# An encoder layer on eight cores: earlier first loads, two stage seams without a barrier, and a rearranged last stage

### Which function is being tuned?

```python
def hybrid_layer(x, ...):                       # d_model 1024, 8 heads x 64, d_rnn 512, d_ff 4096
    xn = rms_norm(x, g_pre_mix)
    q, k, v, u, g_rnn, g_a, g_b = split(xn @ w_in)
    o = stick_breaking_attention(q, k_all, v_all)      # strictly causal, no softmax
    y_a = o @ w_a_out
    uc, conv_new = causal_conv(u, conv_past, w_conv, b_conv)
    hseq, h_last = rg_lru(uc, h_past, w_r, b_r, w_i, b_i, lam)
    y_b = (hseq * gelu(g_rnn)) @ w_b_out
    mix = (sigmoid(g_a) * y_a + sigmoid(g_b) * y_b) @ w_o
    x = x + rms_norm(mix, g_post_mix)
    hf = square(relu(rms_norm(x, g_pre_ffn) @ w_up))
    x = x + rms_norm(hf @ w_down, g_post_ffn)
    return x, k, v, conv_new, h_last
```

### What was edited?

- The sample and first prompt rows and the first eight weight pieces are issued before the constants are built; the constants live in a region that is free then. The recurrent gates' weights are issued behind all projection weights. The load of the second prompt chunk waits for the last projection weight.
- The barrier between first stage and attention is replaced by waits of each engine; attention's rotating buffers lie in one tensor `work` that holds the projection weights before. The first six key loads wait only for the last projection and the last key and value writes; the state stores come behind them.
- The barrier between merge and feed-forward part is gone, and the last row transposes run between the first up groups. Chunks are 512, 512, 384, 384, 384 rows in both stages.
- The last two feed-forward passes alternate by chunk and share one accumulation in PSUM; the last norm and residual follow each chunk. The residual rows come back in five buffers, and rows are stored from the sums' own memory.

```diff
-        pool_setup()
         sync_setup()
-        act_setup()
-        dve_setup()
-        all_engines_wait_for_all()
+        sync_first_rows()
+        pool_first_weights()
+        pool_setup()
+        act_setup()
+        dve_setup()
+        all_engines_wait_for_all(but=(d_gT, d_w1[0], *d_xT))
         sync_stage1()
...
             for s in range(-3, NCH):
                 on(s + 1, sync_keys_out)
                 on(s + 2, sync_own_norm)
+                if s + 4 == 1:
+                    Y.wait_ge(d_w1[4].h, d_w1[4].at(7))
                 if s + 4 >= 1:
                     on(s + 4, sync_x)
...
         dve_stage1()
-        all_engines_wait_for_all()
+        before_states = last_values()
...
-        kv = [sb(es2, f"kv{i}", [128, 2, 512], BF16) for i in range(NKV)]
+        kv = [work[:, i * 1024:(i + 1) * 1024].rearrange("p (a n) -> p a n", a=2) for i in range(NKV)]
...
         def sync_keys():
+            Y.wait_ge(p_prj.h, p_prj.at(("end", NCH - 1)))
+            Y.wait_ge(d_kt.h, d_kt.at(NCH - 1))
+            Y.wait_ge(d_v.h, d_v.at(NCH - 1))
             for l, (hp, c) in enumerate(loads):
+                if l == NKV:
+                    sync_states()
                 if l == 24:
+                    wait_for_first_stage(Y)
                     sync_new_keys()
                     sync_merge_inputs()
...
+        T.wait_ge(a_gate.h, a_gate.at(("i", NCH - 1, 1, 1)))
+        T.wait_ge(a_out.h, a_out.n)
+        T.wait_ge(a_vown.h, a_vown.n)
+        T.wait_ge(v_vout.h, v_vout.n)
+        A.wait_ge(v_xn.h, v_xn.at(NCH - 1))
+        A.wait_ge(p_prj.h, p_prj.at(("end", NCH - 1)))
...
-        groups = [(fg, ci) for fg in range(8) for ci in range(NC)]
+        groups = [(fg, ci) for fg in range(6) for ci in range(NC)] + [(6, 0)]
+        for ci in range(NC):
+            groups += [(7, ci)] + ([(6, ci + 1)] if ci + 1 < NC else [])
+        downs = [[(fg, ci)] for fg in range(6) for ci in range(NC)] + [[(6, ci), (7, ci)] for ci in range(NC)]
...
         def pe_ffn():
-            for g in range(NG + 1):
-                if g < NG:
-                    pe_up(g)
-                if g >= 1:
-                    pe_down(g - 1)
+            taken.clear()
+            taken.extend([[(v_mix, NOWN - 2)], [(v_mix, NOWN - 2)], [(v_mix, NOWN - 1)], [(v_mix, NOWN - 1)]])
+            T.wait_ge(v_mix.h, v_mix.at(NOWN - 3))
+            for g in range(NG):
+                pe_up(g)
+                if g < LAG:
+                    pe_row_transposes(NOWN - LAG + g)
+                for d in downs_after(g):
+                    pe_down(d)
...
+        def load_x1(tl):
+            Y.wait_ge(d_x1[tl % 3].h, d_x1[tl % 3].at(tl))
+            Y.dma_start(out=x1b[tl % NX1][:], in_=X1_d[tl, :, :]).then_inc(d_xy[tl % NX1].h, d_xy[tl % NX1].up(tl, 16))

         def sync_ffn():
-            Y.dma_start(out=gpf[:], in_=gv[2, :, :]).then_inc(d_gpf.h, d_gpf.up(0, 16))
+            Y.wait_ge(v_xb.h, v_xb.at(("f", NOWN - 1)))
+            for tl in range(NX1):
+                load_x1(tl)
             for tl in range(NOWN):
-                if tl >= 2:
-                    Y.wait_ge(d_y[tl % 2].h, d_y[tl % 2].at(tl - 2))
-                Y.dma_start(out=xt[tl % 2][:], in_=X1_d[tl, :, :]).then_inc(d_xy[tl % 2].h, d_xy[tl % 2].up(tl, 16))
-                if tl >= 1:
-                    store_y(tl - 1)
-            store_y(NOWN - 1)
+                Y.wait_ge(v_y.h, v_y.at(tl))
+                dst = y_s[:, :] if tl == 16 else y_own[tl * 128:(tl + 1) * 128, :]
+                Y.dma_start(out=dst, in_=facc[tl]).then_inc(d_y.h, d_y.up(tl, 16))
+                if tl + NX1 < NOWN:
+                    load_x1(tl + NX1)
```

More of the change, by code:

```diff
@@ L95, in program, with all_engines_wait_for_all @@
     waited = {}
-    def all_engines_wait_for_all():
+    def all_engines_wait_for_all(but=()):
         for s in signals:
-            if s.n > waited.get(s.name, 0):
+            if s.n > waited.get(s.name, 0) and s not in but:
                 for e in (T, A, V, G, Y):
@@ L103, in all_engines_wait_for_all, with last_values @@
                 waited[s.name] = s.n
+    def last_values():
+        return [(s.h, s.n) for s in signals if s.n > waited.get(s.name, 0)]
     def sb(stack, name, shape, dtype=F32):
@@ L127, in program @@
         stat = [sb(es, f"stat{i}", [128, 4]) for i in range(4)]
[L128 to L132, removed]
+        GPOST, GPREF, GPOSTF = 0, 1, 2
         taken = []
@@ L202, in dve_setup @@
                 v_const.h, v_const.up("c2"))
-        pool_setup()
-        sync_setup()
-        act_setup()
-        dve_setup()
-        all_engines_wait_for_all()
-        es0.close()
         esq = contextlib.ExitStack()
         es1 = contextlib.ExitStack()
+        work = sb(esq, "work", [128, 28672], BF16)
         QT_all = sb(esq, "QT_all", [128, 4, NTOK], BF16)
         HG_all = sb(esq, "HG_all", [128, 4, NTOK], BF16)
-        W1 = sb(es1, "W1", [128, 8, 2560], BF16)
-        xT = [sb(es1, f"xT{i}", [128, 8, 512]) for i in range(2)]
+        early = HG_all[:, :, :].rearrange("p a n -> p (a n)")[:, 0:2048].bitcast(F32)
+        identf = early[:, 0:128]
+        tmpc = [early[:, 128 + i * 128:256 + i * 128] for i in range(2)]
+        tmpm = [early[:, 384 + i * 256:640 + i * 256] for i in range(2)]
+        W1 = work[:, 0:20480].rearrange("p (k n) -> p k n", k=8)
+        xT = [work[:, 20480:28672].bitcast(F32).rearrange("p (k n) -> p k n", k=8), sb(es1, "xT1", [128, 8, 512])[:, :, :]]
         rb = sb(es1, "rb", [128, 512])
@@ L574, in pe_gates @@
             n = rows(c)
+            if c == SMP and h == 0:
+                T.wait_ge(d_constw.h, d_constw.at("wi"))
             T.wait_ge(g_ucb.h, g_ucb.at((c, h)))
@@ L681, in sync_stage1, with pool_first_weights @@
                 sync_x(c)
+        def pool_first_weights():
+            for kc in range(8):
+                G.dma_start(out=W1[:, kc, UO:UO + 512], in_=w_in[kc * 128:(kc + 1) * 128, UO:UO + 512]).then_inc(
+                    d_w1[0].h, d_w1[0].up(kc, 16))
+        def sync_stage1():
             Y.dma_start(out=ubs[:, :, :, 0:3], in_=sconvT[:, :, :, :]).then_inc(d_state.h, d_state.up("c", 16))
@@ L701, in pool_stage1 @@
             G.memset(onesb[:], 1.0).then_inc(g_zero.h, g_zero.up("ones"))
-            for i, col0 in enumerate((UO, KO, VO, QO, GO)):
+            for i, col0 in ((1, KO), (2, VO), (3, QO), (4, GO)):
                 for kc in range(8):
@@ L769, in program @@
         xnH = sb(eso, "xnH", [128, 8, NTOK], BF16)
[L770 to L773, removed]
+        wgs = sb(eso, "wgs", [128, 6144], BF16)
+        wga = [wgs[:, i * 1024:(i + 1) * 1024].rearrange("p (k n) -> p k n", k=8) for i in range(2)]
+        wgb = [wgs[:, 2048 + i * 1024:2048 + (i + 1) * 1024].rearrange("p (k n) -> p k n", k=8) for i in range(2)]
+        wa = [wgs[:, 4096 + i * 512:4096 + (i + 1) * 512].rearrange("p (k n) -> p k n", k=4) for i in range(2)]
+        wbt = [wgs[:, 5120 + i * 512:5120 + (i + 1) * 512].rearrange("p (k n) -> p k n", k=4) for i in range(2)]
         CLAMP = 2.0 ** 31
+        chunks = [(0, 512), (512, 512), (1024, 384), (1408, 384), (1792, 384)]
+        NC = len(chunks)
         NKV = 6
-        kv = [sb(es2, f"kv{i}", [128, 2, 512], BF16) for i in range(NKV)]
+        kv = [work[:, i * 1024:(i + 1) * 1024].rearrange("p (a n) -> p a n", a=2) for i in range(NKV)]
         ckb = sb(es2, "ckb", [128, 2, 4, 1024], BF16)
@@ L780, in program @@
         cvb = sb(es2, "cvb", [128, 2, 4, 2, 512], BF16)
[L781 to L786, removed]
+        ee = [work[:, 6144 + i * 2048:8192 + i * 2048].rearrange("p (g h n) -> p g h n", g=2, h=2) for i in range(5)]
+        fb = [work[:, 16384 + i * 1024:17408 + i * 1024].rearrange("p (h n) -> p h n", h=2) for i in range(2)]
+        pp = [work[:, 18432 + i * 1024:19456 + i * 1024].rearrange("p (h n) -> p h n", h=2) for i in range(2)]
+        lb = [work[:, 20480 + i * 1024:21504 + i * 1024].rearrange("p (h n) -> p h n", h=2) for i in range(2)]
+        ab = [work[:, 22528 + i * 1024:23552 + i * 1024].rearrange("p (h n) -> p h n", h=2) for i in range(2)]
+        ww = [work[:, 24576 + i * 2048:26624 + i * 2048].rearrange("p (g h n) -> p g h n", g=2, h=2) for i in range(2)]
         d_kv = [signal(f"d_kv{i}") for i in range(NKV)]
@@ L1048, in dve_output @@
                 return
+            if r == 0:
+                wait_for_first_stage(V)
+                for x in (d_state_out,):
+                    V.wait_ge(x.h, x.at("hs"))
             V.wait_ge(p_o.h, p_o.at(n))
@@ L1106, in program @@
         pts = [es.enter_context(nc.psum_tensor(f"pu{i}", [128, 1024], BF16)) for i in range(2)]
[L1109 to L1113, removed]
-        d_gts = signal("d_gts")
[L1115 to L1119, removed]
+        es6 = contextlib.ExitStack()
+        xt = [sb(es6, f"xt{i}", [128, D]) for i in range(2)]
+        gts = sb(es6, "gts", [128, 3, D])
+        d_gts = signal("d_gts")
```

(161 more changed lines are left out.)

100 lines of the change are left out of this document (40 added, 60 removed).

### What did one profiled run look like?

One profiled execution on the slowest core, in us unless ns is written; L12 is line 12 of the kernel. 1 busy time (PEld: TensorE's weight loads), 2 busy tenths in 40 slices (PEclk: granted clock), 3 DMA queues, 4 the chain that ended last, 5 costly groups with the idle time before them and its releaser, 6 DMA issues.

```text
span 2602.2 us, 41339 instructions; the slowest of 8 cores (2588.5 to 2602.2 us)
## 1 busy us (share of the span) xinstructions
PE 2010.2 (77%) x11298; PEld 836.2 (32%) x11298; DVE 1871.9 (72%) x2809; ACT 1754.6 (67%) x2445; POOL 364.5 (14%) x398
## 2 busy tenths in 40 slices
PE   1899888988374777766766776667998599999993
PEld 1444444444121222211221221213444244444441
DVE  1499999998686899999999999995445603434355
ACT  1587888887696999999999999995224441111132
POOL 4122222222101000000000000000110033333321
PEclk8899999999587999999999999999999899999996
DMA  8343334432119111111111111102833423322226
GB/s 164 108 122 104 97 108 119 122 90 54 37 50 186 46 41 42 41 41 38 41 41 37 42 41 37 42 21 43 100 30 116 162 38 43 50 38 33 33 74 185
DMA packets 133758, 185.97 MB, mean 71 GB/s; under 512 B 56608, under 2 KB 91424, under 8 KB 131488
## 3 DMA queue, kind: packets, MB, share of 16 engines
q1 hardware_dynamic: 85936, 148.46, 19.6%
q0 software_dynamic: 47600, 34.87, 10.3%
HBM read 169.91 MB, written 48.26 MB: 84 GB/s over the span
## 4 chain that ended last, share of the span: by engine, by line
PE 36%; ACT 21%; issue 17%; DVE 16%; DMA 6%; SPq 2%; POOL 1%; ACTq 1%; DVEq 1%; POOLq 0%
ACT sb_ee L985 10%; PE big L1364 9%; PE big L1377 8%; DVE sb_uc L563 5%; PE big L1215 5%; ACT sb_lb L993 4%; PE big L920 4%; DMA y_own<-sb_xty 3%; ACT sb_ab L1001 3%; DVE sb_rr L657 2%; DMA sb_W<-w_in 2%; PE po L975 2%; PE big L936 1%; PE big L355 1%; PE pe L355 1%
## 5 line engine op out<-in xcount | busy, mean ns | idle before, releaser
L985 ACT ACTIVATE sb_ee<-big 128x1024 bf16<-128x1024 f32 (+3 forms) x650 | 616.2, 1111 | 36.8 <-PE big L925 36.5
L1042 DVE TENSOR_TENSOR sb_ww<-sb_ee,sb_ab 128x2048 bf16<-128x2048 bf16 (+3 forms) x325 | 346.6, 1067 | 77.1 <-ACT sb_ab L1001 73.0
L993 ACT ACTIVATE sb_lb<-sb_pp 128x1024 bf16<-128x1024 bf16 (+3 forms) x325 | 371.6, 1143 | 8.7 <-DVE sb_pp L1033 8.1
L1443 DVE TENSOR_TENSOR sb_facc<-sb_facc,big 128x512 f32<-128x512 f32 x238 | 162.2, 687 | 290.1 <-PE big L1377 290.0
L1001 ACT ACTIVATE sb_ab<-big 128x1024 bf16<-128x1024 f32 (+3 forms) x325 | 359.8, 1107 | 14.8 <-PE big L936 14.8
L920 PE MATMUL big<-sb_QT_all,sb_kv 64*128 64x512 bf16 (+3 forms) x1280 | 239.5, 364 | 154.4 <-ACT sb_ee L985 100.6
L1401 ACT ACTIVATE sb_rl<-big 128x512 f32<-128x512 f32 (+1 forms) x160 | 85.0, 533 | 328.8 <-PE big L1364 319.1
L936 PE MATMUL big<-sb_lb,sb_ntri 128*128 128x512 bf16 (+3 forms) x650 | 178.9, 358 | 105.3 <-ACT sb_lb L993 104.4
L948 PE MATMUL big<-sb_lb,sb_nutri 128*128 128x512 bf16 (+3 forms) x616 | 168.1, 355 | 101.5 <-ACT sb_ab L1001 100.7
L1007 DVE TENSOR_SCALAR sb_ee<-sb_ee 128x2048 bf16<-128x2048 bf16 (+3 forms) x325 | 199.8, 615 | 48.7 <-ACT sb_ee L985 45.6
L920 PEld LDWEIGHTS big<-sb_QT_all,sb_kv 64*128 64x128 bf16 x1280 | 74.0, 94 | 402.7 <-issue 401.7
(11 more groups left out here) (175 smaller groups left out, 3147.3 us busy)
## 6 DMA issues: line engine op xcount, KB each, us to landing
sb_kv<-KV_d SPq DMA_DIRECT2D x160, 256.0 KB, 2.5
sb_xT<-xT SPq DMA_DIRECT2D x16, 2048.0 KB, 12.1
KV_d<-sb_kvc SPq DMA_DIRECT2D x32, 512.0 KB, 4.5
X_d<-sb_x1s SPq DMA_DIRECT2D x17, 512.0 KB, 3.2
sb_xty<-X_d SPq DMA_DIRECT2D x17, 512.0 KB, 4.3
sb_xt<-xown SPq DMA_DIRECT2D x16, 512.0 KB, 5.2
y_own<-sb_xty SPq DMA_DIRECT2D x16, 512.0 KB, 5.1
sb_W<-w_in POOLq DMA_DIRECT2D x40, 128.0 KB, 28.0
```

The source lines that it names most:

```text
L985: A.activation(out=ee[n % 5][:, g, :, lo:512], in_=ZZ[:, g, :, lo:512], func=AF.Exp).then_inc(a_e.h, a_e.up((n, g)))
L993: A.activation(out=lb[n % 2][:, :, lo:512], in_=pp[n % 2][:, :, lo:512], func=AF.Ln, bias=1.0).then_inc(a_l.h, a_l.up(n))
L1042: V.tensor_tensor(out=ww[n % 2][:, :, :, lo:512], in0=ee[n % 5][:, :, :, lo:512], in1=stick, op=ALU.mult).then_inc(v_w.h, v_w.up(n))
```

### How long did it take before?

| | |
|---|---|
| time, median of 3 runs | 2603.14 us (2601.69 to 2604.48) |
| profiled execution, own time | 2603.51 us |
| profiled execution, span of the slowest core (core 3) | 2602.2 us |
| other cores | 2588.5 to 2600.7 us |
| busy: PE, DVE, ACT, POOL | 77%, 72%, 67%, 14% |
| chain that ended last, by engine | PE 36%, ACT 21%, issue 17%, DVE 16%, DMA 6% |

### Did it help?

Faster: a run takes 2.9% less time than it did.

| | before | after |
|---|---|---|
| time, median | 2603.81 us (4 runs) | 2528.39 us (4 runs) |
| ratio | | 0.9706, 95% interval 0.9687 to 0.9725 |
| profiled execution, own time | 2603.51 us | 2526.99 us |
| profiled execution, span of its slowest core | 2602.2 us (core 3) | 2525.3 us (core 5) |

The account below looks back on a forecast made before the run. No single engine was taken to bound the kernel; each seam acts on its own limit. Gains of 17 + 7 + 12 + 33 = 69 us from 2603 gave 2534 us, range 2518 to 2557 us.

Parts of the forecast that it names:

- The start: First stage: last projection weight lands near 64 us instead of 82.5 us; 17 us gained, since the vector engine follows.
- the second prompt chunk's 2 MB input now waits: Start: this load waits for the last weights instead of sharing the DMA engines with them; weights landing near 64 us.
- about when the sample rows are projected: Start: the held-back input (median 12.1 us) lands about when projection of the sample rows is done.
- Into attention: First stage to attention: with keys prefetched and no barrier, attention is ready when ACT and DVE leave; 7 us gained.
- Into the last stage: Merge to feed-forward: one up group (6.9 us) runs ahead of ACT's release, the second starting near 2071, not 2083 us; 12 us.
- The ending: Last feed-forward passes: rows leave from the sums, five buffers prefetched, rows over two passes; end at 2568.7 us, gaining about 33 us.
- 10 us of PE waits in the joined passes: Ending: a charge of 10 us for joined downs, where relu, square, then down run without lag, five times.
- 11 us behind PE: Ending: a charge of 11 us behind PE, added with the waits to PE's possible end at 2547.7 us.
- even chunks save nothing: Into the last stage: even chunks of 384 save nothing, as matmuls cost by column.
- stretch this: Ending, kernel before: the row buffers' alternating loads and stores stretch PE's possible end of 2547.7 us to 2602 us.
- The transfer jam near 800 us: Attention: named among things that must go wrong together for a slower kernel; the jam doubling costs 48 us; slower 0.02.

### Why was the prediction right, and which of its terms were not?

The forecast was 2534 us, from 69 us of gain in four terms; measured were 2528.39 us and 76.9 us of span. All four places gained by the mechanism that was named, but the start's term was mis-sized, and 8.6 us of losses were not foreseen. The main cause of the outcome is the kernel's two edges: between the slowest cores the start gave 25.5 us, since the weights no longer share the DMA engines with held-back input, and the ending 37.1 us, since the rows no longer crowd one pass; together 62.6 of 76.9. That the total came so near is in part luck: the four terms gave 16.6 us more than forecast, and the unforeseen losses (4.0, 3.1, 1.3 and 0.2 us) took 8.6 us back.

**The start, 17 us forecast, 25.5 us measured: the term that was mis-sized.** It rested on the last projection weight landing at 64 us, and named only the second chunk's 2 MB load as no longer sharing the DMA engines with the weights. It landed at 56.2 us. The step that fell short is "the second prompt chunk's 2 MB input now waits": SyncE's queue is in order, so the hold kept the third chunk's load back too, which the kernel before had issued at 56.0 us while weights were still coming until 82.5 us. With the hold alone taken away, both loads came at 18.3 and 42.6 us, the weights landed at 73.5 us, and the first stage ended 19 us later (median of the cores 672.6 against 653.4 us). That the third chunk's load has a part in it is argued, not shown: the delay of 17.3 us is more than the time that one 2 MB input takes to land (median 12.1 us before, 10.2 us after), and no run holds one of the two loads alone. The Trainium skill, on the page "DMA: Bandwidth & Descriptors", section "Issuing engines are not separate DMA queues", says that transfers started by the scalar, sync or gpsimd engine run on the same 16 DMA engines and interleave; the run without the hold agrees: loads issued by SyncE delayed the weights issued by GpSimd by 17.3 us. Putting the constants and the barrier ahead of the first loads again ended the stage 8.6 us later. Between the medians of the eight cores the start gave 30.4 us, so the slowest cores understate it. That the held load lands "about when the sample rows are projected" held: it is on the chain of the slowest core for 11.4 us from 56.3 us on, and PE stood 2.8 us for the chunk after the sample rows.

**Into attention, 7 us forecast, 7.6 us measured.** The gap on DVE between its last operation of the first stage and its first of attention fell from 7.5 to 0 us.

**Into the last stage, 12 us forecast, 15.4 us measured at the first down matmul, after 3.1 us were lost in the merge.** One up group did run ahead of ACT's release: the first down matmul starts 5.9 us behind the start of ACT's last row statistic; in the kernel before it starts 21.3 us behind it. The traces put the loss down to a new collision, which no run tests: without the barrier the second pass's weights (two loads of 1 MB in bf16) are issued at 1939.7 and 1940.6 us, beside the first residual rows of the merge, and one row's load took 9.83 us where 5.2 us had been the median; DVE waited 3.4 us for it.

```profile
1950.21 9.83 DMA sb_xt<-xown
```

**The ending, 33 us forecast, 37.1 us measured.** The forecast charged 10 us of PE waits in the joined passes and 11 us behind PE. The trace has 6.1 us of waits in five places, and 10 us from the end of PE's last block to the end of the span. That even chunks save nothing held too, as far as the trace goes: 384 rows cost 5.2 us and 512 rows 6.9 us, in proportion.

What the forecast named but did not rank is which half of the new ending does the work. It said that alternating loads and stores "stretch this", which was true of the kernel before: with plain passes and two buffers put back the time rose by 37 us. But with only the two buffers put back, in joined passes, it rose by 4 us, within the noise (1.5 us in the last stage), and with only the plain passes put back by 14 us (10.4 us in the last stage). So the ring of one load behind the store two rows back is harmful because 17 rows must pass it within one pass of 59 us; spread over two passes, its 5.7 us a row fit between PE's blocks.

**Not in the forecast: 4.0 us lost at the barrier ahead of the merge.** The removed barrier's 36 signals were not marked as waited for, so the next barrier walked through them as well. With them left out, PE stood 3 us there instead of 7; whether the time falls is not shown (ratio 0.9685, 0.9634 to 0.9737, against 0.9706).

**Not in the forecast: 1.3 us lost in attention, the sum of two losses and a gain.** The lead over the kernel before is 33.0 us at DVE's first operation of attention and 31.0 us at its first product with the attention weights (L1042 before, L1074 after): GpSimd now clears two tiles while DVE works, and two DVE operations take 1.71 and 1.57 us. In the kernel before, GpSimd had cleared them while DVE stood still, and the same two took 0.23 and 0.29 us. The lead falls again, from 30.7 to 28.7 us, where DVE first writes an attention output and walks through the removed barrier's 36 signals: it stands 1.83 us there, and not at all before.

```profile
659.88 1.82 POOL L889 MEMSET sb_knew<- 128x2048 bf16 x1 [14.79 <-DVE sb_HG_all L665]
660.07 1.71 DVE L1047 TENSOR_SCALAR sb_work<-sb_work 128x256 bf16<-128x256 bf16 x1
661.65 1.88 POOL L890 MEMSET sb_vnew<- 128x2048 bf16 x1
662.10 1.57 DVE L1039 TENSOR_SCALAR sb_work<-sb_work 128x512 bf16<-128x512 bf16 x1
...
689.90 0.69 DVE L1092 CAST sb_OT_all<-po 128x512 bf16<-128x512 f32 x1 [1.83 <-issue]
```

The same three operations before:

```profile
693.12 0.23 DVE L1015 TENSOR_SCALAR sb_fb<-sb_ee 128x256 bf16<-128x256 bf16 x1
693.66 0.29 DVE L1007 TENSOR_SCALAR sb_ee<-sb_ee 128x512 bf16<-128x512 bf16 x1
...
718.64 0.68 DVE L1056 CAST sb_OT_all<-po 128x512 bf16<-128x512 f32 x1
```

The transfer jam near 800 us is not the loss: the lead is 28.4 us at the last such product ahead of it and 31.1 us at the first behind it. No run takes any of the three away alone.

### What carries over to other kernels?

A hold on one transfer of an in-order queue holds all that follow it: when critical loads share the DMA engines, ask which later transfers of the other queue a wait takes along. When a closing stage's rows are limited by a per-row chain (statistic, scale, residual, store), first spread the rows over more matmul work, for instance by joining the last two passes; more buffers helped less here, and almost nothing once the rows were spread. After removing a barrier look at the next one, which inherits the signals, and at what the barrier had kept apart in time.

### What did the runs show of the hardware that was not expected?

A wait whose condition has long been met is not free: 36 of them more cost PE 4.0 us, so about 0.11 us each (7.0 against 3.0 us at the same place). The Trainium skill's page "Advanced Engine Details and Errata", section "Network/Comms", gives 50-100 ns for reading a semaphore's value from a sequencer; a whole wait, at 0.11 us on PE, came out just above that here.

A row's load of 512 KB, 5.2 us in the median before, took 9.83 us beside two weight loads of 1 MB each.

While GpSimd cleared a tile of 128x2048 bf16 (1.82 and 1.88 us), a DVE operation with one input took 1.71 and 1.57 us instead of 0.23 and 0.29 us, and ended within 0.15 us of the clearing; one with two inputs between them took its usual 0.29 us. The eight cores agree within 0.01 us; that the clearing is the cause is read from this coincidence.
